# Expert rows gathered in two bounded passes, one for either half of the expert table, in an encoder block on eight cores

## The chip, the cores and the metric

The kernel runs on one Trainium2 chip, as one program on 8 cores. Every core has its own tensor engine (PE), vector engine (DVE), scalar engine (ACT), GpSimd (POOL), SyncE (SP) and 16 DMA engines. The metric is the device time of the slowest core, in microseconds (us), the median over runs.

## What is computed

The reference is one layer of an encoder block: two attention mixers, an output projection, and a feed-forward part with product-key experts. The last part is the one that the change touches. For each of 256 tokens and each of 8 heads it picks the best 16 of 16384 experts, reads one row `u` and one row `v` of 2048 floats for each, and sums:

```python
q = (xc @ w_query).reshape(PEER_CHUNK, PEER_HEADS, 2, PEER_KEY_DIM // 2)
s = jnp.einsum('chpk,pnk->chpn', q, sub_keys).astype(jnp.float32)
s1, i1 = lax.top_k(s[:, :, 0], PEER_TOPK)
s2, i2 = lax.top_k(s[:, :, 1], PEER_TOPK)
...
sc, ci = lax.top_k(cand, PEER_TOPK)
e = (jnp.take_along_axis(i1, ci // PEER_TOPK, axis=-1) * PEER_N_KEYS
     + jnp.take_along_axis(i2, ci % PEER_TOPK, axis=-1))
g = jax.nn.softmax(sc, axis=-1)
u = expert_u[e]
v = expert_v[e]
a = jax.nn.gelu(jnp.einsum('cd,chkd->chk', xc, u).astype(jnp.float32))
return jnp.einsum('chk,chkd->cd', (g * a).astype(xc.dtype), v)
```

## The kernel before

Each core owns 32 tokens. It first streams all weights of the layer once, in chunks of 1 MB and later in pairs of 2 MB, through a ring of eight places (`w_slot`, `w_pair`); SP issues about half of the chunks and POOL the others (L313, L409). This part fills the first 411 us of the span.

Then comes the expert part. A token has 8 x 16 = 128 expert rows, and a core so has 32 x 128 = 4096 of them. They come in 32 tiles (`TILES`) of 128 rows. One tile holds 16 rows of each of 4 heads for each of two tokens; rows 16j to 16j+15 of a tile are the 16 experts of one head of one token, best first. The host has laid `u` and `v` side by side, so that an expert row of `in_experts` has 4096 floats, 16 KB, and a tile has 2 MB. The row numbers lie in `expert`, one column of 128 for every tile; DVE writes them from PSUM in `take_experts` (L1018), for tiles 0 to 15 first (`idx_ready` 1) and later for 16 to 31. The tiles go through five places (`uv_slot`, `UV_RING = 5`), which lie over the weights' ring.

POOL issues the gathers in order (L477): for tile i it waits until the place is free, then issues one indirect DMA of 128 rows. The first five places come free as the last weights are used (`cut_used`, `chunk_used`), the later ones when PE has summed tile i-5 (`uv_used`). It does not wait for any landing; a landing adds 16 to `uv_landed` of that place. The last two tiles (`WHOLE = 30` and on) come in halves: `u` of 30, `u` of 31 (L483), `v` of 30 (L487), and `v` of 31 in two parts (L493).

For each tile PE spreads the token's vector to PSUM (L1432), DVE multiplies the `u` half with it and sums, in two pieces (the dot, L1066), ACT makes the weight (L709, L713), and PE adds the weighted `v` half into `mid` (L1445), which counts up `uv_used`. After tile 31 DVE adds the residual (L1080) and SP stores 256 KB.

Of the kernel before, what the change touches and what calls it, by code (L numbers as in the profile page):

```python
# [26 lines left out]
U32 = mybir.dt.uint32  # L27
ALU = mybir.AluOpType
# [4 lines left out]
P = 128  # L33
# [15 lines left out]
KEYS = 128  # L49
# [10 lines left out]
UV_RING = RING // 2 + 1  # L60
# [3 lines left out]
WAVES = 2  # L64
PAIRS = OWN // 2
# [57 lines left out]
gate1_exp gate1_den gate1_ready gate2_exp gate2_den gate2_ready  # L123
m_half m_other m_ready h2_ready x2g_ready ss2_ready ss2_done ln2_ready rstd2_ready
q2_ready x2_ready x_hi_ready x_rest_ready x_lo_ready x_lo2_ready xp_pool xp_ready sel_ready
top_step best_step decode_step best_shift routed e_ready e_spread idx_ready
g_exp g_sum_ready g_inv_ready g_ready g_wide_ready g_spread z_zeroed
bx_ready dot_done gelu_ready z_ready uv_used first_rows_done out_ready stored""".split()

# [1 line left out]
def block_kernel(nc, a, out):  # L131

    ctx = ExitStack()
    with ctx:
# [65 lines left out]
        g_sum, g_inv = place("g_sum", [P, WAVES]), place("g_inv", [P, WAVES])  # L200
        expert_f = place("expert_f", [P, WAVES, TOPK])
        expert = place("expert", [P, WAVES, PAIRS], U32)
        gate_t = place("gate_t", [P, WAVES, PAIRS, 2])
        last_rows = place("last_rows", [P, 2, SPLIT], U32)
        last_parts = place("last_parts", [P, 2], U32)
# [115 lines left out]
        def uv_of(i):  # L321

            assert N_CHUNKS % RING == 0
            return uv_slot[(i + UV_RING - 1) % UV_RING]

        def full(eng, name):

# [4 lines left out]
        def free_of(name):  # L332

            return turn_free[TURN[name] % 2]
# [41 lines left out]
        def _(pool):  # L376
# [82 lines left out]

            pool.wait_ge(ev["xp_pool"], 2 * GROUPS)  # L460
            half_rows = a["experts"].rearrange("n (b d) -> (n b) d", b=2)
            for i in range(TILES):
                wave, u = i // PAIRS, i % PAIRS
                if u == 0:

                    pool.wait_ge(ev["idx_ready"], wave + 1)
                if i == 0:

                    pool.wait_ge(ev["cut_used"], len(CUTS))
                elif i < UV_RING:  # L470

                    pool.wait_ge(chunk_used, N_CHUNKS - RING + 2 * i)
                else:

                    pool.wait_ge(ev["uv_used"], i - UV_RING + 1)
                if i < WHOLE:
                    pool.indirect_dma_start(uv_of(i)[:], None, a["experts"],  # L477
                                            bass.IndirectOffsetOnAxis(ap=expert[:, wave, u:u + 1], axis=0)) \
                        .then_inc(uv_landed[i % UV_RING], 16)
                else:  # L480
                    if i == WHOLE:
                        pool.wait_ge(ev["last_rows_ready"], 2)
                    pool.indirect_dma_start(uv_of(i)[:, 0:D], None, half_rows,  # L483
                                            bass.IndirectOffsetOnAxis(ap=last_rows[:, 0, i - WHOLE:i - WHOLE + 1], axis=0)) \
                        .then_inc(uv_landed[i % UV_RING], 16)
            for s in range(SPLIT - 1):
                pool.indirect_dma_start(uv_of(WHOLE + s)[:, D:2 * D], None, half_rows,  # L487
                                        bass.IndirectOffsetOnAxis(ap=last_rows[:, 1, s:s + 1], axis=0)) \
                    .then_inc(v_landed[s], 16)
# [233 lines left out]
        def _(dve):  # L723
# [291 lines left out]
            def take_experts(w):  # L1015

                bank = full(dve, f"E{w}")
                dve.tensor_copy(expert[:, w, :], bank[:, 0:PAIRS]).then_inc(ev["idx_ready"], 1)  # L1018
                if w == WAVES - 1:

                    for half in range(2):
                        dve.tensor_scalar(last_rows[:, half, :], bank[:, PAIRS - SPLIT:PAIRS], 2.0, float(half),
                                          ALU.mult, ALU.add).then_inc(ev["last_rows_ready"], 1)
                    for b in range(2):
                        dve.tensor_scalar(last_parts[:, b:b + 1], bank[:, PAIRS - 1:PAIRS], 4.0, 2.0 + b, ALU.mult, ALU.add) \
                            .then_inc(ev["last_parts_ready"], 1)
                    dve.wait_ge(ev["last_rows_ready"], 2)
                    dve.wait_ge(ev["last_parts_ready"], 2)
                dve.wait_ge(ev["idx_ready"], w + 1)
                dve.nop().then_inc(free_of(f"E{w}"), 1)  # L1030

                dve.wait_ge(ev["g_exp"], w + 1)
                dve.tensor_reduce(g_sum[:, w:w + 1], gates_e[:, w, :], AX.X, ALU.add).then_inc(ev["g_sum_ready"], 1)
                dve.wait_ge(ev["g_sum_ready"], w + 1)
                dve.reciprocal(g_inv[:, w:w + 1], g_sum[:, w:w + 1]).then_inc(ev["g_inv_ready"], 1)
                dve.wait_ge(ev["g_inv_ready"], w + 1)
                dve.tensor_scalar(gates_e[:, w, :], gates_e[:, w, :], g_inv[:, w:w + 1], None, ALU.mult).then_inc(ev["g_ready"], 1)
                dve.wait_ge(ev["g_ready"], w + 1)
                in_own_block(g_wide[:, w, :, :], gates_e[:, w, :]).then_inc(ev["g_wide_ready"], 1)
# [17 lines left out]

            for i in range(WAVES * PAIRS):
                dve.wait_ge(uv_landed[i % UV_RING], 16 * (i // UV_RING + 1))  # L1060
                for b in range(2):
                    half = slice(b * D // 2, (b + 1) * D // 2)
                    if i:
# [524 lines left out]
```

## Time and profile before

| | before |
|---|---|
| time, median of 2 runs | 618.99 us (618.09 to 619.89) |
| profiled execution, its own time | 620.61 us |
| its span on the slowest core (core 0) | 618.8 us; other cores 612.8 to 615.6 |
| busy: PE, DVE, ACT, POOL | 74%, 36%, 21%, 14% of the span |
| DMA, mean over the span | 331 GB/s, 204.71 MB in 21600 packets |
| DMA queue 0 (issued by POOL) | 121.64 MB |
| chain that ended last | DMA 55%, PE 35% |

The page cuts the span into 40 slices of 15.5 us; a digit is a busy share in tenths. "Idle before" is the time an engine stood still just ahead of an instruction, and the arrow names what ended it.

### The profile page before, as it was taken

The page shows a single profiled execution, that of the slowest core. Times are in us where ns is not written, and L with a number is a line of the kernel's source. Part 1 is how long each engine was busy: PE and PEld are TensorE (multiplying, and loading weights), DVE is VectorE, ACT ScalarE, POOL GpSimd, SP SyncE. Part 2 cuts the span into 40 slices and gives each one's busy share as a digit, 9 for nine tenths or more (in the row PEclk, how much of TensorE's full clock was granted, in tenths as well). Part 3 has the DMA queues.
Part 4 walks back from the last instruction along what each step waited for, and adds up shares of the span by engine and source line. Part 5 has one row for each costly group of instructions (what it writes and reads, how often), then busy time and mean ns, then how long its engine had stood idle before and what let it go on. Part 6 is the DMA issues. An engine that isn't in the chain of part 4 may idle for free.

```text
span 618.8 us, 6150 instructions; the slowest of 8 cores (612.8 to 618.8 us)
## 1 busy us (share of the span) xinstructions
PE 456.8 (74%) x2464; PEld 211.2 (34%) x2464; DVE 223.6 (36%) x402; ACT 130.0 (21%) x223; POOL 83.8 (14%) x119
## 2 busy tenths in 40 slices
PE   2939999799999998867447356566756676767676
PEld 1616565366656555532103002223212121211212
DVE  4503222262242757563100002052934334343435
ACT  5303112332232737441000003001201010101101
POOL 2400122201010012010000003020111111111120
PEclk9978888688888899997776776665566555556656
DMA  8999999999999999999999999989999999999995
GB/s 246 333 342 338 338 324 342 339 341 330 337 335 323 304 337 342 341 340 345 343 348 328 342 339 339 347 302 322 332 343 346 342 343 342 347 350 343 342 329 186
DMA packets 21600, 204.71 MB, mean 331 GB/s; under 512 B 2718, under 2 KB 3136, under 8 KB 4036
## 3 DMA queue, kind: packets, MB, share of 16 engines
q0 software_dynamic: 11376, 121.64, 57.4%
q1 hardware_dynamic: 10196, 82.68, 40.1%
q8 instruction: 19, 0.31, 0.2%
q14 instruction: 9, 0.07, 0.0%
HBM read 204.05 MB, written 0.26 MB: 330 GB/s over the span
## 4 chain that ended last, share of the span: by engine, by line
DMA 55%; PE 35%; issue 3%; DVE 2%; SPq 2%; ACT 1%; POOL 1%; POOLq 0%; DVEq 0%
DMA w_pair<-in_weights 32%; DMA uv_slot<-in_experts,expert 19%; PE kv L1115 12%; PE kv L1124 6%; PE side L1099 4%; DMA uv_slot<-in_experts,last_rows 3%; PE mid L1134 2%; PE kv L1432 2%; PE mid L1445 2%; PE kv L1099 2%; PE turn L1099 2%; PE kv L1385 1%; DVE w_lo L738 1%; SPq L367 1%; PE mid L1272 1%
## 5 line engine op out<-in xcount | busy, mean ns | idle before, releaser
L738 DVE TENSOR_TENSOR w_lo<-w_pair,w_hi 128x1024 fp32r<-128x1024 f32 x64 | 78.0, 1253 | 111.5 <-ACT w_hi L521 111.2
L1066 DVE CUSTOM_DVE_ANT_0 junk<-uv_slot,kv 128x1024 f32<-128x1024 f32 x64 | 75.6, 1218 | 113.9 <-DMA uv_slot<-in_experts,expert 95.6
L521 ACT ACTIVATE w_hi<-w_pair 128x1024 fp32r<-128x1024 f32 x64 | 65.9, 1053 | 111.9 <-DMA w_pair<-in_weights 104.1
L1115 PE MATMUL kv<-w_hi,tok_hi 128*128 128x512 f32 (+1 forms) x192 | 68.7, 442 | 3.2 <-ACT w_hi L521 3.1
L1115 PE MATMUL kv<-w_hi,tok_lo 128*128 128x512 f32 (+1 forms) x192 | 65.5, 426 | 0.0
L1445 PE MATMUL mid<-uv_slot,z 128*32 128x512 f32 x256 | 60.8, 1037 | 1.1 <-DMA uv_slot<-in_experts,last_rows 1.1
L1124 PE MATMUL kv<-w_lo,tok_hi 128*128 128x512 f32 (+1 forms) x192 | 59.5, 422 | 2.0 <-DVE w_lo L738 1.9
L1432 PE MATMUL kv<-xp,sel_high 96*128 96x512 f32 x64 | 36.6, 691 | 29.4 <-DVE dot L1066 29.4
L1432 PE MATMUL kv<-xp,sel_low 96*128 96x512 f32 x64 | 34.7, 660 | 26.3 <-DVE dot L1066 26.3
L477 POOL DMA_INDIRECT uv_slot<-in_experts,expert x30 | 28.2, 940 | 163.4 <-PE mid L1445 129.4
L409 POOL DMA_DIRECT2D w_pair<-in_weights x36 | 19.5, 541 | 194.3 <-PE side L1099 82.1
L1115 PEld LDWEIGHTS kv<-w_hi,tok_hi 128*128 128x128 f32 (+1 forms) x192 | 36.4, 201 | 26.9 <-issue 18.1
L709 ACT ACTIVATE act_t<-dot 128x1 f32<-128x1 f32 x32 | 9.4, 295 | 160.6 <-DVE dot L1066 160.6
L1115 PEld LDWEIGHTS kv<-w_hi,tok_lo 128*128 128x128 f32 (+1 forms) x192 | 38.8, 202 | 10.9
L1124 PEld LDWEIGHTS kv<-w_lo,tok_hi 128*128 128x128 f32 (+1 forms) x192 | 37.4, 198 | 14.6 <-DVE w_lo L738 5.0
L1099 PE MATMUL side<-w_pair,tok_f 128*32 128x512 f32 x256 | 36.5, 680 | 4.2 <-DMA w_pair<-in_weights 4.2
L1099 PE MATMUL kv<-w_pair,m_t 128*32 128x512 f32 x128 | 24.4, 881 | 20.0 <-DMA w_pair<-in_weights 20.0
L1432 PEld LDWEIGHTS kv<-xp,sel_high 96*128 96x128 f32 x64 | 15.7, 302 | 66.3 <-DVE dot L1066 66.3
L1099 PE MATMUL kv<-w_pair,o_t 128*32 128x512 f32 x128 | 22.6, 829 | 20.7 <-DMA w_pair<-in_weights 20.7
L1385 PE MATMUL kv<-w_pair,x_t 128*32 128x256 f32 x256 | 24.7, 552 | 16.9 <-DMA w_pair<-in_weights 16.9
L1134 PE MATMUL mid<-w_pair,tok_f 128*32 128x256 f32 x256 | 21.8, 470 | 20.7 <-DVE tok_lo L754 11.3
L1432 PEld LDWEIGHTS kv<-xp,sel_low 96*128 96x128 f32 x64 | 15.0, 289 | 56.1 <-DVE dot L1066 55.9
(233 smaller groups left out, 300.5 us busy)
## 6 DMA issues: line engine op xcount, KB each, us to landing
w_pair<-in_weights SPq DMA_DIRECT2D x44, 1024.0 KB, 17.7
w_pair<-in_weights POOLq DMA_DIRECT2D x36, 1024.0 KB, 15.6
w_pair<-in_weights SPq DMA_DIRECT2D x16, 2048.0 KB, 21.6
w_pair<-in_weights POOLq DMA_DIRECT2D x8, 2048.0 KB, 21.0
hid<-in_hid SPq DMA_DIRECT2D x4, 544.0 KB, 10.4
uv_slot<-in_experts,expert POOLq DMA_INDIRECT x30, 24.4
out_h<-out_sb SPq DMA_DIRECT2D x1, 256.0 KB, 2.0
rpb<-in_rpb SPq DMA_DIRECT2D x1, 224.0 KB
```

What stands on the lines that cost most here:

```text
L409: pool.dma_start(w_slot[n % RING][:], a["weights"][n]).then_inc(pool_landed[n % RING // 2], 16)
L477: pool.indirect_dma_start(uv_of(i)[:], None, a["experts"], bass.IndirectOffsetOnAxis(ap=expert[:, wave, u:u + 1], axis=0)) \
L521: act.activation(w_hi[i % SPLITS][:], w_slot[n % RING][:, first:first + 1024], ACT.Copy).then_inc(ev["hi_ready"], 1)
L738: dve.tensor_tensor(w_lo[i % SPLITS][:], w_slot[n % RING][:, first:first + 1024], w_hi[i % SPLITS][:].bitcast(F32), ALU.subtract).then_inc ...
L1066: dve.tensor_tensor_reduce(junk[:, half], uv_of(i)[:, half], kv[:, half], 1.0, 0.0, ALU.mult, ALU.add, dot[:, i, b:b + 1]).then_inc(ev["do ...
L1099: ins = pe.matmul(bank[g * OWN:(g + 1) * OWN, :], lhs, w[:, g * GC:(g + 1) * GC], start=first, stop=last, skip_group_check=True)
L1115: ins = pe.matmul(kv[0:size, base + 512 * h:base + 512 * (h + 1)], tok[:, k, first:first + size], hi[:, 512 * h:512 * (h + 1)], start=k == ...
L1124: ins = pe.matmul(kv[0:size, base + 512 * h:base + 512 * (h + 1)], tok_hi[:, k, first:first + size], lo[:, 512 * h:512 * (h + 1)], start=F ...
L1134: ins = pe.matmul(mid[g * OWN:(g + 1) * OWN, 0:256], tok_f[:, k, 1, :], w[:, 1024 * c + 256 * g:1024 * c + 256 * (g + 1)], start=k == 0, s ...
L1385: ins = pe.matmul(query[wave][g * OWN:(g + 1) * OWN, :], x2_t[:, k % 4, k // 4 * OWN:(k // 4 + 1) * OWN], w[:, 1024 * c + 256 * g:1024 * c ...
L1432: ins = pe.matmul(kv[:, g * GC:(g + 1) * GC], pair, xp[:, g * GC:(g + 1) * GC], start=True, stop=True)
L1445: ins = pe.matmul(mid[g * OWN:(g + 1) * OWN, :], z[:, i % Z_RING, OWN - 1 - u:2 * OWN - 1 - u], uv_of(i)[:, D + g * GC:D + (g + 1) * GC], ...
```

## The change

DVE's wait for tile i now asks for both counts (`gathered`). The two last tiles are gathered as before. `upper` is made by two more small DVE operations for each wave.

```diff
+        low_mark = place("low_mark", [P, PAIRS])
+        upper = place("upper", [P, WAVES, PAIRS], U32)
...
+        def gathered(i):
+
+            return sum(32 if m < WHOLE else 16 for m in range(i % UV_RING, i + 1, UV_RING))
...
-            for i in range(TILES):
+            last_row = KEYS * KEYS - 1
+            def lower_rows(i):
+
                 wave, u = i // PAIRS, i % PAIRS
                 if u == 0:
 
                     pool.wait_ge(ev["idx_ready"], wave + 1)
+                    pool.wait_ge(ev["upper_ready"], wave + 1)
...
                 if i < WHOLE:
                     pool.indirect_dma_start(uv_of(i)[:], None, a["experts"],
-                                            bass.IndirectOffsetOnAxis(ap=expert[:, wave, u:u + 1], axis=0)) \
+                                            bass.IndirectOffsetOnAxis(ap=expert[:, wave, u:u + 1], axis=0),
+                                            bounds_check=last_row // 2, oob_is_err=False) \
                         .then_inc(uv_landed[i % UV_RING], 16)
...
+            def upper_rows(i):
+
+                pool.wait_ge(uv_landed[i % UV_RING], gathered(i) - 16)
+                pool.indirect_dma_start(uv_of(i)[:], None, a["experts"],
+                                        bass.IndirectOffsetOnAxis(ap=upper[:, i // PAIRS, i % PAIRS:i % PAIRS + 1], axis=0),
+                                        bounds_check=last_row, oob_is_err=False) \
+                    .then_inc(uv_landed[i % UV_RING], 16)
+
+            lower_rows(0)
+            for i in range(1, TILES):
+                lower_rows(i)
+                if i <= WHOLE:
+                    upper_rows(i - 1)
...
+                if w:
+                    dve.wait_ge(ev["upper_ready"], w)
+                dve.tensor_scalar(low_mark[:], bank[:, 0:PAIRS], float(KEYS * KEYS // 2), float(KEYS * KEYS), ALU.is_lt, ALU.mult) \
+                    .then_inc(ev["low_marked"], 1)
+                dve.wait_ge(ev["low_marked"], w + 1)
+                dve.tensor_tensor(upper[:, w, :], bank[:, 0:PAIRS], low_mark[:], ALU.add).then_inc(ev["upper_ready"], 1)
...
-                dve.wait_ge(uv_landed[i % UV_RING], 16 * (i // UV_RING + 1))
+                dve.wait_ge(uv_landed[i % UV_RING], gathered(i))
```

POOL's queue at the start of the expert part, before the change: one gather a tile, and waits only for a free place (`uv_slot_63` is the place of tile 0, 59 to 62 those of tiles 1 to 4).

```order
81 L477 DMA uv_slot_63<-in_experts,expert 128x4096 [waits cut_used,idx_ready,xp_pool]
82 L477 DMA uv_slot_59<-in_experts,expert 128x4096 [waits chunk_used]
83 L477 DMA uv_slot_60<-in_experts,expert 128x4096 [waits chunk_used]
84 L477 DMA uv_slot_61<-in_experts,expert 128x4096 [waits chunk_used]
85 L477 DMA uv_slot_62<-in_experts,expert 128x4096 [waits chunk_used]
86 L477 DMA uv_slot_63<-in_experts,expert 128x4096 [waits uv_used]
```

The same place of POOL's queue after the change:

```order
81 L486 DMA uv_slot_63<-in_experts,expert 128x4096 [waits upper_ready,cut_used,idx_ready,xp_pool]
82 L486 DMA uv_slot_59<-in_experts,expert 128x4096 [waits chunk_used]
83 L500 DMA uv_slot_63<-in_experts,upper 128x4096 [waits uv_landed0]
84 L486 DMA uv_slot_60<-in_experts,expert 128x4096 [waits chunk_used]
85 L500 DMA uv_slot_59<-in_experts,upper 128x4096 [waits uv_landed1]
86 L486 DMA uv_slot_61<-in_experts,expert 128x4096 [waits chunk_used]
87 L500 DMA uv_slot_60<-in_experts,upper 128x4096 [waits uv_landed2]
```

Between two first gathers there now stands a second gather of the tile before, with a wait for a landing; every later gather of the queue stands behind that wait.

POOL's queue where the whole tiles end, after the change (before it, rows L477, L483, L483, L487, L493, L493 follow each other there):

```order
138 L486 DMA uv_slot_62<-in_experts,expert 128x4096 [waits uv_used]
139 L500 DMA uv_slot_61<-in_experts,upper 128x4096 [waits uv_landed3]
140 L493 DMA uv_slot_59<-in_experts,last_rows 128x2048 [waits last_rows_ready,uv_used]
```

Then, in the same queue:

```order
141 L500 DMA uv_slot_62<-in_experts,upper 128x4096 [waits uv_landed4]
142 L493 DMA uv_slot_59<-in_experts,last_rows 128x2048 [waits uv_used]
143 L511 DMA uv_slot_63<-in_experts,last_rows 128x2048
144 L517 DMA uv_slot_59<-in_experts,last_parts 128x1024 [waits last_parts_ready]
145 L517 DMA uv_slot_59<-in_experts,last_parts 128x1024
```

The last second gather, that of tile 29, stands between the `u` halves of tiles 30 and 31; the three `v` gathers at the end are where they were.

## Rows read from the trace of the kernel before

**Rows 1.** The page's 40 slices: DMA busy share in tenths, and GB/s.

```profile
DMA  8999999999999999999999999989999999999995
GB/s 246 333 342 338 338 324 342 339 341 330 337 335 323 304 337 342 341 340 345 343 348 328 342 339 339 347 302 322 332 343 346 342 343 342 347 350 343 342 329 186
```

**Rows 2.** Stretches of the span: engines' busy time, clock, DMA share, GB/s.

```profile
core 0: us, PE busy (x) PEld busy (x) DVE busy (x) ACT busy (x) POOL busy (x), PEclk, DMA share, GB/s
408.00:410.00 2.00, 1.12 (x13) 0.24 (x6) 1.72 (x5) 0.14 (x1) 0.00 (x0) 0.50 0.95 360
410.00:412.00 2.00, 2.00 (x18) 0.89 (x18) 1.09 (x5) 0.07 (x1) 0.55 (x1) 0.50 0.49 188
412.00:414.00 2.00, 1.66 (x14) 0.90 (x14) 0.19 (x1) 0.00 (x0) 1.43 (x2) 0.50 0.79 188
...
450.00:500.00 50.00, 32.36 (x96) 8.95 (x96) 19.72 (x33) 4.74 (x16) 7.56 (x9) 0.57 1.00 344
...
550.00:600.00 50.00, 34.12 (x100) 9.52 (x98) 19.48 (x34) 5.33 (x18) 9.37 (x10) 0.57 0.99 341
```

**Rows 3.** Waits of DVE between 426 and 610 us: total, times, longest.

```profile
DVE junk L1066 <- DMA uv_slot<-in_experts,expert: 95.6, 26, 4.5
```

**Rows 4.** Order of time on all engines around one tile (start, us, engine, line).

```profile
505.06 0.94 POOL L477 DMA_INDIRECT uv_slot<-in_experts,expert  x1 [4.19 <-PE mid L1445]
505.89 1.22 DVE L1066 CUSTOM_DVE_ANT_0 junk<-uv_slot,kv 128x1024 f32<-128x1024 f32 x1 [4.27 <-DMA uv_slot<-in_experts,expert]
...
509.47 1.93 PE L1445 MATMUL mid<-uv_slot,z 128*32 128x512 f32 x8
511.70 0.94 POOL L477 DMA_INDIRECT uv_slot<-in_experts,expert  x1 [5.70 <-PE mid L1445]
512.14 1.22 DVE L1066 CUSTOM_DVE_ANT_0 junk<-uv_slot,kv 128x1024 f32<-128x1024 f32 x1 [3.88 <-DMA uv_slot<-in_experts,expert]
```

**Rows 5.** The tile `uv_slot` at L477: the gathers, and their time to landing.

```profile
L477 POOL DMA_INDIRECT uv_slot<-in_experts,expert x30: 936/937/1011, 411.4 to 578.3; - x30
...
DMA to landing us min/median/max: 13.2/24.4/26.6
```

**Rows 6.** POOL's first gathers in order of time.

```profile
411.45 1.01 POOL L477 DMA_INDIRECT uv_slot<-in_experts,expert  x1 [23.82 <-issue]
412.77 0.96 POOL L477 DMA_INDIRECT uv_slot<-in_experts,expert  x1 [0.30 <-issue]
414.04 0.94 POOL L477 DMA_INDIRECT uv_slot<-in_experts,expert  x1 [0.30 <-issue]
417.04 0.94 POOL L477 DMA_INDIRECT uv_slot<-in_experts,expert  x1 [2.07 <-PE kv L1385]
425.46 0.94 POOL L477 DMA_INDIRECT uv_slot<-in_experts,expert  x1 [7.47 <-PE kv L1385]
```

**Rows 7.** DVE where the row numbers are written, in order of time.

```profile
410.44 0.17 DVE L1018 CAST expert<-turn 128x16 uint32<-128x16 f32 x1 [0.61 <-PE turn L1407]
410.76 0.17 DVE L1033 TENSOR_REDUCE g_sum<-gates_e 128x1 f32<-128x16 f32 x1
```

**Rows 8.** POOL's waits between 450 and 600 us.

```profile
POOL uv_slot L477 <- PE mid L1445: 110.1, 22, 5.9
```

**Rows 9.** DMA issues of the page: KB each, median us to landing.

```profile
out_h<-out_sb SPq DMA_DIRECT2D x1, 256.0 KB, 2.0
...
gain<-in_gain SPq DMA_DIRECT2D x1, 8.0 KB, 2.2
```

**Rows 10.** The end of the chain that ended last (start, us, what).

```profile
591.84 19.52 DMA uv_slot<-in_experts,last_rows
611.35 0.14 issue
611.49 3.40 PE mid L1445 x14
614.89 0.02 issue
614.92 0.68 DVE out_sb L1080
```

More of the change, by code:

```diff
@@ L125 @@
 q2_ready x2_ready x_hi_ready x_rest_ready x_lo_ready x_lo2_ready xp_pool xp_ready sel_ready
-top_step best_step decode_step best_shift routed e_ready e_spread idx_ready
+top_step best_step decode_step best_shift routed e_ready e_spread idx_ready low_marked upper_ready
 g_exp g_sum_ready g_inv_ready g_ready g_wide_ready g_spread z_zeroed
@@ L1029, in take_experts @@
                 dve.wait_ge(ev["idx_ready"], w + 1)
+                dve.wait_ge(ev["upper_ready"], w + 1)
                 dve.nop().then_inc(free_of(f"E{w}"), 1)
```

## The prediction

> **What bounds the kernel now.** I read the page's 40 slices first. The DMA share is 9 tenths in nearly every slice and the rate stands at 320 to 350 GB/s from one end to the other [rows 1]. The kernel is a stream of bytes; the engines follow. The stretches tell the same of the expert part: share 1.00 at 344 GB/s from 450 to 500 us, 0.99 at 341 late in the stage, while DVE is busy for 19.7 of 50 us there [rows 2]. The waits say what that means for a tile: DVE's dot stood still 26 times, 95.6 us in all, for a landing of expert rows [rows 3]. So in this stage the time is the bytes over the rate, and whatever keeps a DMA engine without work costs its time in full; work on POOL, DVE or PE costs nothing until it does that.
>
> One tile is 128 rows of 16 KB, 2.097 MB. At 344 GB/s that is 6.1 us a tile; with 16 engines and 8 rows for each, one row occupies an engine for 6.1/8 = 0.76 us.
>
> How much cover is there? A gather lands 24.4 us after it was issued [rows 5]. That is four tiles of queued rows (24.4/6.1) ahead of every engine. Behind a landing, tile i needs 5.8 us until its place is free: dot at 505.89, sum at 509.47, next gather at 511.70 [rows 4]. POOL's waits are waits for this (110.1 us, 22 times) and for nothing else [rows 8]. The slack of the queue is thus four tiles now, and an engine that runs some microseconds behind the others hurts nobody.
>
> **The change, part by part.**
>
> *Bytes.* Every expert row is in exactly one of the two halves, so the rows moved are the same 128 a tile, if a row that is left out moves nothing. No row of the trace shows a gather with a bound. From below a left-out row costs nothing; from above it costs as much as a row that is moved: 30 tiles x 128 rows left out / 16 engines x 0.76 us = 182 us. I take nothing, since leaving out is what the operation is for, and keep the 182 us as a rival.
>
> *POOL.* 30 more gathers. One holds POOL 0.94 us, and the next follows 0.30 us later [rows 6]. 30 x 1.24 = 37 us, against 110.1 us of idle POOL in 450 to 600 alone [rows 8]. In a tile's 6.1 us POOL now has 2.5 us of issuing. Nothing by itself. Without that cover (a bounded gather of over 3 us) POOL would be the bound; the nearest rows, 30 gathers without a bound, all lie between 0.936 and 1.011 us [rows 5].
>
> *DVE.* Two operations of 128x16 a wave, like the cast of 0.17 us at 410.44; the next operation of the kind starts 0.32 us after it [rows 7]. Tile 0's first gather now waits for both, so it starts some 0.5 us later than 411.45. At that moment the DMA engines are already running dry (share 0.49 in 410 to 412, 0.79 in 412 to 414 [rows 2]), since the weights are in and the first gather has not begun. So this 0.5 us is lost in full: **+0.5 us**. In wave 1 the same pair lies under a full queue: nothing.
>
> *The new wait.* This is the part that matters. POOL's order is L0, L1, (L0 landed) U0, L2, (L1 landed) U1, L3, and so on, where L and U are the first and second gather of a tile. Queued behind each wait are U(i) and every later gather. The wait for a free place is no longer the last one to end: when L(i) has landed, tile i-3 was whole about 1.5 tiles, 9 us, earlier, and it needs 5.8 us until it is summed. What ends last is the landing. And at the moment when L(i) lands, all that is queued is U(i-1) and L(i+1): about 128 rows, 6.1 us, one tile where there were four.
>
> Refilling takes a round trip: POOL's 0.94 us, then the way to the engines. The nearest rows to an empty queue are the two small transfers that land 2.0 and 2.2 us after issue [rows 9]; I take 2.2 us until the first row of U(i) moves. If the 16 engines were in step, 6.1 us of queued rows would cover 2.2 us, and the loss would be zero: that is the lower end. The upper end is that nothing is queued and each of 30 tiles pays the trip and the issue, 3.1 us: 94 us.
>
> They are not in step, because the halves are not spread evenly. Half of the rows are under 8192 (the keys are random), so one engine has 8 rows of a tile in either gather together, but 4 +- 1.4 in L alone if rows fall independently. When the slowest of 16 engines finishes L(i), it has moved some 3.5 rows more than the mean one had to. All engines have moved as many by then, if they go at one pace. An engine whose L(i) and L(i+1) hold together b rows (mean 8, deviation 2) then has b - 3.5 rows left, 4.5 on average, and needs 2.9 (2.2/0.76) to last through the trip. Going through the binomial terms of b = 6, 5, 4 and 3 or less (0.122, 0.067, 0.028, 0.011, short by 0.4, 1.4, 2.4 and 2.9 rows) gives 0.24 rows, 0.18 us for each engine and tile. The 16 experts of a head come sorted and often share their first key, which decides the half; clumped rows make the deviation nearer 3, and the same sum gives about 0.6 rows, 0.45 us. Against that, an idle engine leaves its share of the rate to others: 360 GB/s was reached in 408 to 410 us, where 344 is usual [rows 2]. I choose 0.25 us a tile, near the lower figure: 28 tiles in steady state x 0.25 = **+7 us**.
>
> *The start.* Before, three tiles are queued by 415 us, a fourth at 417 [rows 6]. Now POOL has L0 and L1, one tile, until L0 has landed at about 412 + 2.2 + 4 x 0.76 = 417.2. L1 lasts 3 us more on an engine in step, and U0 arrives 2.2 us later. A slowest engine 1 to 2 us behind breaks this: **+1.5 us**.
>
> *The end.* U29 stands between the `u` halves of tiles 30 and 31, the last three gathers are unchanged, and the chain after the last landing (611.35 to the end) is as before [rows 10]. Nothing.
>
> *Order.* A tile is whole 1 MB, 3 us, later in the stream than before, as L of the next one goes ahead. The stream's end does not move by that.
>
> Sum: 0.5 + 7 + 1.5 = +9 us. The profiled span is 618.8 us and the median of the runs 618.99, the same within a fifth of a microsecond, so the forecast is **628 us**, 1.5% slower. About 2%, 12.4 us, is what a measurement of this kernel can tell from no change.
>
> A rule on the other side of this sum: the Trainium skill, "DMA: Bandwidth & Descriptors", section "Rules for kernel authors", advises against two transfers to disjoint halves of the partitions, as both go over the same 16 engines one after the other. By it nothing can be won here; the trace agrees so far as all gathers show one rate.
>
> **The rivals.**
>
> *B, the queue holds (0.15).* The mean engine has 3.4 us of rows left when it needs 2.2. If halves fall evenly on engines, or the others take up all that an idle one leaves, only the start counts: 619 to 621 us, say 620.
>
> *C, engines run dry at every tile (0.30).* The place is POOL's wait for L(i). The round trip is longer than 2.2 us (a bounded gather may hold POOL longer), or engines are further apart than one row's worth. From about 3.4 us of trip plus lag, the mean engine is idle in each tile, no longer the unlucky one. At 0.7 us a tile: 28 x 0.7 + 2 = 21.6 us, 641 us. It decides for "slower" from 0.37 us a tile on (10.4/28). For it speaks that a landing counts the slowest of 16; against it that 128 rows are queued.
>
> *F, the whole trip of every second gather shows (0.03).* 29 x 2.2 = 64 us, 683 us. Against it speak the 6.1 us that are queued. The Trainium skill, "DMA: Bandwidth & Descriptors", section "Anatomy of one DMA — SWDGE (gpsimd) path", puts a fixed cost of about 2.0 us on every DMA beside its bytes; by that figure, as an estimate, 60 us if nothing were queued behind.
>
> *D, left-out rows take a moved row's time (0.03).* 182 + 9 us: 810 us. This is also the case that the change does not do what it says.
>
> *E, the stream gets faster (0.07).* Fewer rows at once, all of one half of the table, could let a row pass quicker. At the 360 GB/s of 408 to 410 us [rows 2] instead of 342, the 63 MB of whole tiles take 175 instead of 184 us: 610 us. It needs that the rate, not the engines, is the limit, and that it depends on how rows are picked; against it, the stage's rate is that of the plain weight loads [rows 1]. 0.02 of this goes beyond 2%.
>
> **How the numbers follow.** Forecast 0.42 (622 to 631), B 0.15, C 0.30, F 0.03, D 0.03, E 0.07. Within 2%: 0.42 + 0.15 + 0.05 = 0.62. Slower: 0.30 + 0.03 + 0.03 = 0.36. Faster: 0.02. The range 617 to 645 leaves out D, F, most of E and the upper quarter of C, about 0.2. The likeliest case's own range is 622 to 631.
>
> **What would show it.** Right: from 415 to 605 us the DMA share falls from 0.99 to some 0.95 and the rate to about 328 GB/s; the time from issue to landing falls from 24.4 to 7 to 12 us; POOL waits for a landing at the second gathers, no longer for PE at the first; 60 whole-tile gathers at about 0.94 us; bytes unchanged at 204.7 MB. Wrong: a share still at 0.99 (B); a rate under 315 GB/s (C); more bytes or packets' time (D); a gather on POOL far over 1 us; a rate above 350 (E). The step I trust least is the 0.25 us a tile.

## The result, and the profile after

| | before | after |
|---|---|---|
| time, median of 2 runs | 618.99 us | 650.47 us (649.93 to 651.02) |
| ratio to before | | 1.0506, interval 1.0486 to 1.0527 |
| span of the profiled execution, slowest core | 618.8 us (core 0) | 648.1 us (core 7); others 638.2 to 646.4 |
| DMA packets, bytes | 21600, 204.71 MB | 25921, 204.73 MB |
| POOL busy | 14% | 18% |

The kernel is 31.5 us slower, 5.1%. The forecast was 628 us, its range 617 to 645: the direction was right, the size too small by a factor of 3.5 (9 us forecast, 31.5 measured), and the time fell outside the range, past the rival that was called "engines run dry at every tile" (641 us).

The page's slices of the kernel after answer to [rows 1]. Up to slice 25 the DMA row reads as before; in the expert part it falls from 9 to 6, 7 and 8, and the rate from about 343 to between 246 and 326 GB/s.

```profile
DMA  8999999999999999999999999678998799898984
GB/s 234 331 342 337 341 336 337 342 337 335 339 340 339 343 340 334 343 337 345 339 346 339 334 344 334 246 252 283 326 311 299 263 322 309 278 300 282 326 302 170
DMA packets 25921, 204.73 MB, mean 316 GB/s; under 512 B 7038, under 2 KB 7456, under 8 KB 8356
```

The stretches of core 7 answer to [rows 2] (engines' busy time, clock, DMA share, GB/s).

```profile
core 7: us, PE busy (x) PEld busy (x) DVE busy (x) ACT busy (x) POOL busy (x), PEclk, DMA share, GB/s
410.00:412.00 2.00, 1.14 (x10) 0.71 (x14) 0.19 (x1) 0.00 (x0) 1.65 (x2) 0.50 0.78 172
412.00:414.00 2.00, 2.00 (x24) 0.94 (x20) 0.00 (x0) 0.00 (x0) 0.00 (x0) 0.50 0.54 164
414.00:420.00 6.00, 2.26 (x28) 0.83 (x24) 0.00 (x0) 0.00 (x0) 0.00 (x0) 0.78 0.74 309
420.00:426.00 6.00, 4.27 (x34) 2.00 (x25) 0.00 (x0) 2.14 (x3) 3.96 (x4) 0.81 0.45 145
426.00:600.00 174.00, 101.04 (x292) 29.87 (x292) 66.33 (x144) 16.99 (x51) 47.68 (x48) 0.54 0.88 296
```

From 426 to 600 us the share is 0.88 at 296 GB/s; before, the eight cores stood at 0.99 to 1.00 and 340 to 342 there. The lowest share is at the start: 0.45 at 145 GB/s from 420 to 426 us on this core.

The gathers and their landings answer to [rows 5] and [rows 6].

```profile
L486 POOL DMA_INDIRECT uv_slot<-in_experts,expert x30: 986/990/1082, 409.6 to 609.4; - x30
L500 POOL DMA_INDIRECT uv_slot<-in_experts,upper x30: 984/988/1230, 420.6 to 622.7; - x30
...
DMA to landing us min/median/max: 7.9/11.5/15.7
```

POOL's first gathers in order of time (start, us):

```profile
409.55 1.08 POOL L486 DMA_INDIRECT uv_slot<-in_experts,expert  x1 [26.32 <-issue]
410.91 1.02 POOL L486 DMA_INDIRECT uv_slot<-in_experts,expert  x1 [0.27 <-issue]
420.62 0.99 POOL L500 DMA_INDIRECT uv_slot<-in_experts,upper  x1 [8.70 <-PE kv L1416]
```

A gather now lands 11.5 us after its issue where it was 24.4: far fewer rows stand queued. "L" is the first gather of a tile and "U" the second, as in the prediction. POOL issued L0 at 409.55 and could issue U0 only at 420.62. The arrow of that row names PE, but U0 waits for nothing but L0's landing; the trace has the last increments of that landing at 419.8 us, 0.8 us ahead of U0.

POOL's waits on the kernel after between 430 and 630 us answer to [rows 8], and DVE's between 426 and 640 us to [rows 3].

```profile
POOL uv_slot L500 <- DMA uv_slot<-in_experts,expert: 136.4, 28, 10.6
```

```profile
DVE junk L1097 <- DMA uv_slot<-in_experts,upper: 143.8, 30, 19.2
```

POOL no longer waits for a place that PE frees; it waits 28 times for a landing. DVE waits 143.8 us for rows; 19.2 of them stand ahead of tile 0, where the kernel before stood 16.1 us and the profile names PE. Without that wait it is 124.6 us against 95.6, 29 us more.

### The profile page after: what moved, and what is told of

It is laid out like the page before. It is cut to its first block, busy times and chain, and to the rows that moved or that the text cites. A ratio compares the mean times of both kernels' runs of the same rounds, so it can differ in the third digit from the quotient of the medians.

```text
span 648.1 us, 6245 instructions; the slowest of 8 cores (638.2 to 648.1 us)
## 1 busy us (share of the span) xinstructions
PE 444.8 (69%) x2464; PEld 200.8 (31%) x2464; DVE 224.0 (35%) x406; ACT 129.5 (20%) x223; POOL 113.6 (18%) x149
## 2 busy tenths in 40 slices
DMA packets 25921, 204.73 MB, mean 316 GB/s; under 512 B 7038, under 2 KB 7456, under 8 KB 8356
## 4 chain that ended last, share of the span: by engine, by line
DMA 69%; PE 20%; issue 4%; POOL 3%; SPq 2%; DVE 1%; ACT 1%; POOLq 0%; DVEq 0%; ACTq 0%
DMA w_pair<-in_weights 41%; DMA uv_slot<-in_experts,expert 26%; PE kv L1146 7%; PE kv L1155 3%; POOL uv_slot L500 2%; PE side L1130 2%; PE kv L1130 2%; PE mid L1165 2%; DMA uv_slot<-in_experts,upper 2%; PE turn L1130 1%; PE kv L1416 1%; DVE w_lo L762 1%; SPq L373 1%; ACT w_hi L545 1%; SPq L364 1%
## 5 line engine op out<-in xcount | busy, mean ns | idle before, releaser
L1097 DVE CUSTOM_DVE_ANT_0 junk<-uv_slot,kv 128x1024 f32<-128x1024 f32 x64 | 75.6, 1219 | 145.9 <-DMA uv_slot<-in_experts,upper 143.8
L1146 PE MATMUL kv<-w_hi,tok_hi 128*128 128x512 f32 (+1 forms) x192 | 65.6, 424 | 5.7 <-ACT w_hi L545 5.6
L1146 PE MATMUL kv<-w_hi,tok_lo 128*128 128x512 f32 (+1 forms) x192 | 62.2, 406 | 0.0
L1155 PE MATMUL kv<-w_lo,tok_hi 128*128 128x512 f32 (+1 forms) x192 | 56.4, 402 | 4.5 <-DVE w_lo L762 4.4
L1476 PE MATMUL mid<-uv_slot,z 128*32 128x512 f32 x256 | 58.3, 1003 | 1.4 <-ACT z L737 1.4
L500 POOL DMA_INDIRECT uv_slot<-in_experts,upper x30 | 29.9, 996 | 145.4 <-DMA uv_slot<-in_experts,expert 136.4
L1146 PEld LDWEIGHTS kv<-w_hi,tok_hi 128*128 128x128 f32 (+1 forms) x192 | 33.9, 189 | 29.3 <-issue 18.7
L1155 PEld LDWEIGHTS kv<-w_lo,tok_hi 128*128 128x128 f32 (+1 forms) x192 | 33.9, 180 | 18.2 <-DVE w_lo L762 9.0
L1146 PEld LDWEIGHTS kv<-w_hi,tok_lo 128*128 128x128 f32 (+1 forms) x192 | 36.0, 188 | 10.8
L1130 PE MATMUL side<-w_pair,tok_f 128*32 128x512 f32 x256 | 32.9, 612 | 9.1 <-DMA w_pair<-in_weights 9.1
L1130 PE MATMUL kv<-w_pair,o_t 128*32 128x512 f32 x128 | 26.3, 952 | 18.4 <-DMA w_pair<-in_weights 18.4
L1416 PE MATMUL kv<-w_pair,x_t 128*32 128x256 f32 x256 | 24.8, 551 | 19.2 <-DMA w_pair<-in_weights 19.2
```

What stands on the lines that cost most here:

```text
L500: pool.indirect_dma_start(uv_of(i)[:], None, a["experts"], bass.IndirectOffsetOnAxis(ap=upper[:, i // PAIRS, i % PAIRS:i % PAIRS + 1], axi ...
L1097: dve.tensor_tensor_reduce(junk[:, half], uv_of(i)[:, half], kv[:, half], 1.0, 0.0, ALU.mult, ALU.add, dot[:, i, b:b + 1]).then_inc(ev["do ...
L1130: ins = pe.matmul(bank[g * OWN:(g + 1) * OWN, :], lhs, w[:, g * GC:(g + 1) * GC], start=first, stop=last, skip_group_check=True)
L1146: ins = pe.matmul(kv[0:size, base + 512 * h:base + 512 * (h + 1)], tok[:, k, first:first + size], hi[:, 512 * h:512 * (h + 1)], start=k == ...
L1155: ins = pe.matmul(kv[0:size, base + 512 * h:base + 512 * (h + 1)], tok_hi[:, k, first:first + size], lo[:, 512 * h:512 * (h + 1)], start=F ...
L1416: ins = pe.matmul(query[wave][g * OWN:(g + 1) * OWN, :], x2_t[:, k % 4, k // 4 * OWN:(k // 4 + 1) * OWN], w[:, 1024 * c + 256 * g:1024 * c ...
```

## The experiments

Every ratio below is to the kernel before, run beside it on the same chip; that kernel's median lay between 616.9 and 626.0 us in the four studies, so the ratios compare and the bare times do not. A difference in microseconds is the ratio less one, times that median. After the first result the first theory was: the 16 DMA engines get uneven numbers of rows in L, and with one tile of queued rows that is not covered. Its rivals were the shallow queue by itself (with even engines), and a cost of the bounded gathers or of their number.

### Two gathers, the wait, and the depth, each with even engines

**Two gathers, no bound, no wait.** All 128 rows of a tile come as 128 `u` halves, then 128 `v` halves; the wait for the landing is dropped.

```diff
-                dve.tensor_copy(expert[:, w, :], bank[:, 0:PAIRS]).then_inc(ev["idx_ready"], 1)
+                dve.tensor_scalar(expert[:, w, :], bank[:, 0:PAIRS], 2.0, 0.0, ALU.mult, ALU.add).then_inc(ev["idx_ready"], 1)
+                dve.tensor_scalar(upper[:, w, :], bank[:, 0:PAIRS], 2.0, 1.0, ALU.mult, ALU.add).then_inc(ev["upper_ready"], 1)
...
-                    pool.indirect_dma_start(uv_of(i)[:], None, a["experts"],
+                    pool.indirect_dma_start(uv_of(i)[:, 0:D], None, half_rows,
...
-                pool.wait_ge(uv_landed[i % UV_RING], gathered(i) - 16)
-                pool.indirect_dma_start(uv_of(i)[:], None, a["experts"],
+                pool.indirect_dma_start(uv_of(i)[:, D:2 * D], None, half_rows,
```

> Every whole tile comes in two gathers of 128 half rows (8 KB each): the u halves, then the v halves of the tile before; no bound, no wait for a landing. This is the doubled number of gathers alone. Theory 1 (halves are uneven over the DMA engines), theory 2 (one queued tile is too little, as the engines do not keep step) and theory 3 (the bounded gathers cost something themselves): all say no loss, 618 to 623 us. If two gathers as such cost what was lost, it is near 650.

Measured: ratio 1.0088 (1.0062 to 1.0114), 5.5 us. More than any theory said. Gathering twice, and in rows of 8 KB, costs something by itself; why was not taken further.

**The same with the wait.** Only the `wait_ge` line is back.

> The same two gathers of half rows, with the wait of the changed kernel: the second one only after the first has landed. Every engine has exactly half of its bytes in either gather, and nothing is bounded or left out. Theory 1 (uneven halves): 620 to 627 us. Theory 2 (one tile queued is too little by itself): 640 to 650 us. Theory 3 (bounds): 620 to 627 us.

Measured: ratio 1.0131 (1.0083 to 1.0179), 8.2 us. The wait adds 2.7 us to the version without it, which is not clear of the two intervals, and the whole is a quarter of the changed kernel's loss. The shallow queue by itself (640 to 650 us expected) is out as the cause of the whole.

**Bounded gathers, every other row.** Which gather brings a row goes by its place in the tile and no longer by its number. `odd_row` is 1 in its two columns for even and odd places, and both bounds are 16383.

```diff
+                    dve.tensor_scalar(place_off[:], odd_row[:], float(KEYS * KEYS), None, ALU.mult).then_inc(ev["low_marked"], 1)
...
+                dve.tensor_scalar(expert[:, w, :], bank[:, 0:PAIRS], place_off[:, 1:2], None, ALU.add).then_inc(ev["idx_ready"], 1)
+                dve.tensor_scalar(upper[:, w, :], bank[:, 0:PAIRS], place_off[:, 0:1], None, ALU.add).then_inc(ev["upper_ready"], 1)
```

> Bounded gathers as in the changed kernel, but which rows are left out goes by the place in the tile: even places in the first, odd places in the second. If an engine moves neighbouring rows of a tile, each has 4 and 4. Theory 1 (uneven halves): 620 to 628 us. Theory 2: 640 to 650 us. Theory 3 (bounded gathers cost): 645 to 652 us, as changed.

Measured: ratio 1.0117 (1.0066 to 1.0168), 7.3 us. This kernel has every part of the change: 60 bounded gathers, half of the rows left out of each, the wait, the order. Only the unevenness is gone, and with it three quarters of the loss.

**Whole tiles, one tile queued.** On the kernel before; tile i waits for the landing of tile i-2.

```diff
+                if i >= 2:
+                    pool.wait_ge(uv_landed[(i - 2) % UV_RING], 16 * ((i - 2) // UV_RING + 1))
```

> The kernel before, whole-tile gathers, but tile i is issued only when tile i-2 has landed, so that at that moment one tile, exactly 8 rows for each engine, is queued, which is the changed kernel's cover without its unevenness. Theory 1 (uneven halves): 619 to 626 us. Theory 2 (depth by itself): 635 to 650 us. Theory 3: 619 to 626 us.

Measured: ratio 1.0086 (1.0058 to 1.0113), 5.4 us. Core 2, 426 to 600 us:

```profile
426.00:600.00 174.00, 115.66 (x366) 34.56 (x358) 74.05 (x154) 20.90 (x60) 25.75 (x28) 0.56 0.99 332
```

The share stayed at 0.98 to 1.00 on all eight cores, so next to none of this loss is idle engines in that stretch.

**Whole tiles, two tiles queued.** The same with `i - 3`.

> As one_tile_queued (which was 5.4 us above the kernel before), but tile i waits for the landing of tile i-3, so that two tiles stand queued. If what one_tile_queued lost was engines running dry, this loses 0 to 2 us. If the wait for a landing costs in another way, it stays at 4 us or more.

Measured: ratio 1.0012 (0.9997 to 1.0027). With even engines one queued tile costs 5 us and two cost nothing, where the kernel before has four.

**A bound that leaves nothing out**, on the kernel before:

```diff
+                                            bounds_check=KEYS * KEYS - 1, oob_is_err=False) \
```

> The kernel before with a bound on each whole-tile gather that leaves nothing out. POOL should hold each 0.99 instead of 0.94 us. All theories but theory 3: 0 to 1 us above the kernel before. Theory 3 (a bounded gather costs something in the DMA engines): 5 us or more.

Measured: ratio 1.0004 (0.9994 to 1.0014). The gathers of this kernel:

```profile
L477 POOL DMA_INDIRECT uv_slot<-in_experts,expert x30: 988/989/1128, 406.5 to 574.4; - x30
```

A bounded gather holds POOL 0.99 us instead of 0.94, and nothing else changes.

**The kernel before, unchanged**, for its trace in this study:

> The kernel before, unchanged, so that its trace on this chip stands beside the others: ratio 1.00. If the plain stream is slower on this chip (624 to 626 us was measured beside the first studies, 619 at first), the rate in the expert part should be 336 to 340 GB/s at a DMA share of 0.99, against 341 to 344 in the first trace.

Ratio 1.0003 (0.9985 to 1.0020), 617.07 us. The plain stream was not slower on this chip, and the rate was 342 GB/s, not the 336 to 340 expected for that case:

```profile
426.00:600.00 174.00, 119.67 (x355) 34.29 (x353) 78.36 (x163) 20.07 (x62) 28.09 (x30) 0.55 0.99 342
```

### How uneven, and over which engines

**The changed kernel again**, beside the next three:

> The changed kernel, on the same chip and beside the same runs of the kernel before as the next three. 1.050 of the time before, as first measured, so about 31 us above it.

Ratio 1.0489 (1.0429 to 1.0549), 30.6 us.

**Blocks of 16.** As every_other, with the existing `own_half` in place of `odd_row`: L brings places 0-15, 32-47 and so on.

> As every_other, but the first gather brings places 0-15, 32-47, 64-79, 96-111 of a tile and the second the others. Theory 1 (loss goes with unevenness over engines): if an engine moves 8 neighbouring rows, or four and four that lie 32 apart, half of the engines have all 8 rows in the first gather and the others none, so the loss is at least that of the changed kernel, 25 to 60 us above the kernel before. If rows go round the engines one by one (place modulo 16), each has 4 and 4 and the loss is 5 to 10 us. Theory 2 (the wait alone) says 5 to 10 us in every case.

Measured: ratio 1.0332 (1.0274 to 1.0390), 20.8 us, under the 25 to 60 expected. On its slowest core (core 3, 426 to 600 us):

```profile
426.00:600.00 174.00, 103.16 (x302) 30.97 (x302) 67.22 (x143) 18.75 (x53) 50.48 (x51) 0.57 0.97 305
```

The share stands at 0.96 to 0.99 over the eight cores, and the rate at 302 to 322 GB/s: in this stretch the rows are slower, and the engines hardly idle.

**Blocks of 32.** The same with `pick`: L brings places 0-31 and 64-95.

> The first gather brings places 0-31 and 64-95 of a tile, the second the others. If an engine moves 8 neighbouring rows, it is again all or none: 25 to 60 us above the kernel before. If an engine moves four rows and four that lie 32 apart, or every sixteenth row, it has 4 and 4: 5 to 10 us above. Together with blocks_of_16 this tells which rows share an engine.

Measured: ratio 1.0124 (1.0064 to 1.0183), 7.8 us, as good as every other place (7.3).

The pair narrows down which rows share an engine. Eight neighbouring places would have made both slow, every sixteenth place both quick. An engine that moves four neighbours and four more that lie 32 further makes the first slow and the second quick, and that is what was measured. The Trainium skill, "DMA: Bandwidth & Descriptors", section "The descriptor swizzle", gives this very layout for a transfer to 128 partitions; these two runs agree with it for a gather. Only which places go first differs between the two, and the loss goes from 7.8 to 20.8 us. Still, all-or-none with a steady alternation costs less than the changed kernel's 30.6, where the numbers jump from tile to tile.

**Mixed bits.** The row's gather goes by whether bits 0 and 7 of its number differ.

```diff
+                dve.tensor_scalar(shifted[:], whole_e[:], 7, None, ALU.logical_shift_right).then_inc(ev["low_marked"], 1)
...
+                dve.tensor_tensor(shifted[:], shifted[:], whole_e[:], ALU.bitwise_xor).then_inc(ev["low_marked"], 1)
...
+                dve.tensor_scalar(shifted[:], shifted[:], 1, None, ALU.bitwise_and).then_inc(ev["low_marked"], 1)
```

> The changed kernel, but a row goes to the first or second gather by whether bits 0 and 7 of its number differ, not by the half of the table. That takes the clumps away that sorted experts make: with rows of a tile placed on engines as blocks_of_16 and blocks_of_32 suggest, the router's own numbers give a deviation of 1.4 rows for an engine and first gather, against 1.9 with halves of the table, and 4 on average in both. Seven small DVE operations more ahead of the first gather cost 1 to 2 us. Theory 1 with clumps: 12 to 20 us above the kernel before, clearly under the changed kernel's 31. Rival (any split by the data costs the same, as each leaves out rows unevenly): 28 us or more.

Measured: ratio 1.0421 (1.0397 to 1.0446), 26.0 us. Neither side was met. Without the clumps 4.6 us of 30.6 are gone, more than the rival allows; but rows that fall independently still cost some 17 us over the even split, 1.5 us for the DVE operations taken off. So most of the loss comes from random numbers as such, and the step that called those 0.18 us a tile was wrong, not only the choice for clumps. The run bears on one more rival: in the changed kernel each gather reads one half of the table, here both read all of it. Whatever that costs is within the same 4.6 us.

**How far apart the engines are.** A landing is 16 increments of the place's semaphore, and the traces keep the time of each, though not the engine's name. Read as one for each engine, they show the spread. The table has the time from the first to the last increment (median from 426 to 600 us, all cores, of the places whose increments are all recorded), the mean DMA share and rate of the eight cores, and the loss.

| run | first to last, L | first to last, U | share 414 to 426 | share 426 to 600 | GB/s 426 to 600 | loss, us |
|---|---|---|---|---|---|---|
| kernel before | 5.6 | | 0.99 | 0.99 | 342 | |
| one_tile_queued | 1.5 | | 0.92 | 0.99 | 331 | 5.4 |
| every_other | 1.4 | 1.6 | 0.71 | 1.00 | 326 | 7.3 |
| blocks_of_32 | 1.5 | 1.5 | 0.71 | 1.00 | 326 | 7.8 |
| blocks_of_16 | 3.0 | 6.0 | 0.51 | 0.97 | 311 | 20.8 |
| mixed_bits | 5.4 | 4.5 | 0.73 | 0.92 | 312 | 26.0 |
| changed kernel | 5.8 | 5.2 | 0.67 | 0.89 | 302 | 31.5 |
| six_places_two_behind (below) | 8.4 | 7.4 | 0.87 | 0.98 | 332 | 11.0 |

Four tiles deep, the engines of the kernel before are as far apart as those of the changed one, and it costs nothing. With one tile queued, a wait holds evenly loaded engines within 1.4 to 1.8 us (the last in u_then_v_waited); with random halves they stay nearly 6 us apart. In the changed kernel share and rate fell alike (to 0.89 and 0.88 of before), so its loss is idle engines; in the even versions the share is full and the rows are slower.

### Depth against unevenness

**The second gather two tiles behind.**

```diff
             lower_rows(0)
-            for i in range(1, TILES):
+            lower_rows(1)
+            for i in range(2, TILES):
                 lower_rows(i)
-                if i <= WHOLE:
-                    upper_rows(i - 1)
+                upper_rows(i - 2)
```

> The changed kernel with its second gather issued two tiles behind the first instead of one (order L0, L1, L2, U0, L3, U1): at a landing two tiles are queued instead of one. Theory 1 says that queued rows cover unevenness: loss falls from 31 to 5 to 15 us above the kernel before. Rival: the five places now bind, since a tile is whole later and its place comes free later, and the loss stays at 20 us or more.

Measured: ratio 1.0434 (1.0380 to 1.0488), 27.2 us: the rival's side. POOL's waits between 430 and 630 us name what took over:

```profile
POOL uv_slot L486 <- PE mid L1476: 112.7, 22, 9.9
```

A tile is whole later, so its place comes free later, and five places do not let the queue grow. That left depth untested, so two more kernels have a sixth place. It lies over memory that is free by then; the dot's unused product goes to a smaller tile.

**Six places, the order unchanged.**

```diff
-UV_RING = RING // 2 + 1
+UV_RING = RING // 2 + 2
...
-        junk = place("junk", [P, D], at=at_tok)
+        junk = place("junk", [P, D // 2])
...
-                    if i:
-                        dve.wait_ge(ev["dot_done"], 2 * i - 1 + b)
+                    if i or b:
+                        dve.wait_ge(ev["dot_done"], 2 * i + b)
```

> The changed kernel with six places for tiles instead of five (the sixth over memory that is free by then; the dot's unused product goes to a smaller tile, with one more wait between its two pieces). POOL waited for landings and not for places in the changed kernel, so a sixth place alone changes little: 28 to 33 us above the kernel before. If places were what bound, it falls below 20.

Measured: ratio 1.0489 (1.0457 to 1.0521), 30.3 us. Places did not bind the changed kernel.

**Six places, second gather two behind.** Both edits.

> Six places, and the second gather two tiles behind the first, so that two tiles are queued at a landing and places bind less than in second_two_behind. If queued rows cover the unevenness: 8 to 20 us above the kernel before, and the DMA share in the expert part back to 0.93 or more. If depth is not the matter: 26 us or more.

Measured: ratio 1.0177 (1.0160 to 1.0194), 11.0 us. Two thirds of the loss is gone with the same bytes, the same 60 bounded gathers and the same uneven rows. Its stretch from 426 to 600 us (core 3; columns as above) and POOL's waits from 430 to 630 us:

```profile
426.00:600.00 174.00, 107.38 (x319) 32.83 (x320) 75.65 (x155) 18.68 (x57) 52.54 (x54) 0.55 0.97 327
```

```profile
POOL uv_slot L501 <- DMA uv_slot<-in_experts,expert: 76.2, 21, 7.2
POOL uv_slot L487 <- PE mid L1477: 28.6, 13, 4.2
```

The share is back at 0.97, and the waits for a landing fell from 133.8 us in six_places to 76.2.

```profile
POOL uv_slot L501 <- DMA uv_slot<-in_experts,expert: 133.8, 28, 7.6
```

**A longer way round.** POOL clears a spare tile between the landing and U.

```diff
                 pool.wait_ge(uv_landed[i % UV_RING], gathered(i) - 16)
+                pool.memset(spare[:], 0.0).then_inc(ev["z_zeroed"], 1)
+                pool.wait_ge(ev["z_zeroed"], i + 2)
```

> The changed kernel, but after each landing POOL clears a spare 128x1024 tile (0.95 us) before it issues the second gather, so that the way from a landing to the next rows is 1.0 us longer. If engines run dry in nearly every tile, each of the 30 waits costs most of it: 15 to 30 us more than the changed kernel, 45 to 60 above the kernel before. If the loss has another cause, as places or the rows' own speed: 0 to 5 us more.

Measured: ratio 1.0569 (1.0551 to 1.0587), 35.3 us, against 30.3 for six_places beside it, which stands for the changed kernel here (1.0489 both). From a landing to the start of U go 1.79 us where six_places has 0.75 (both near 600 us in the chain that ended last). 30 trips, each 1.0 us longer, cost 5 us in all, a sixth of what they add. That is the upper edge of the second expectation (0 to 5 us more), far from the first (15 to 30). That kernel's POOL waits for landings, 430 to 630 us:

```profile
POOL spare L502 <- DMA uv_slot<-in_experts,expert: 90.4, 28, 8.0
```

They shrank from 136.4 us in the changed kernel to 90.4: POOL came later, and found the landing nearer.

## Why the prediction was wrong, step by step

**What bounds the kernel** was right: the stream of bytes did, and the whole loss lies in the stretch where the DMA share fell, 0.99 to 0.88 from 426 us on and more at the start. The four tiles of slack [rows 5] were right as a reading too.

**Bytes**: right, a left-out row costs nothing that shows. The packets rose by 4321: 30 more gathers bring 30 x 16 = 480 completions, and 30 x 128 = 3840 rows left out make the other 3840; all are under 512 B (2718 to 7038), and the bytes rose by 0.02 MB. Rival D is refuted. every_other has all of these packets and 7.3 us of loss.

**POOL** and **DVE**: right. 0.99 us a gather, 30 more of them, and POOL was idle for more than 136 us all the same. From the write of the row numbers to the first gather go 1.50 us (408.05 to 409.55) instead of 1.01, the 0.5 us forecast.

**The new wait**: right in kind, and this is the step that failed: its term of 0.25 us a tile, 7 us in all. The landing does end last (136.4 us in 28 waits), the queue does hold about one tile (11.5 us from issue to landing for two half gathers in turn). But the term measured (31.5 - 4.4)/28 = 0.97 us, 27 us in all, with 4.4 us for the start as below. Its working, part by part:

- *The choice of the low figure.* The sum gave 0.18 us for independent rows and 0.45 for clumped ones, and 0.25 was chosen on the ground that idle engines leave their rate to others. They did not: the rate fell from 342 to 302 GB/s on the mean of the cores, as far as the share. Even the high figure is under half of what came.
- *The surplus of the slowest*, 3.5 rows, was about right. The last increment of L's landing comes 3.0 us behind the middle of the 16 in the changed kernel and 2.6 us in mixed_bits, 3.9 and 3.4 rows of 0.76 us.
- *Independent rows.* mixed_bits has the spread that the sum was made for, and lost 0.6 to 0.7 us a tile more than the even split: (26.0 - 7.3)/28, less up to 1.5 us for its DVE operations, an estimate (1.7 us from 406.13 to the end of the last one, where the changed kernel has 0.5). The sum says 0.18. With 3.9 rows and the deviation of 2.7 that the router's numbers give for two gathers (1.9 for one, in the expectation of mixed_bits), it gives some 0.4 us for the changed kernel, an estimate, where 0.97 came. So the form of the sum is off, and not only its inputs. It starts every landing with engines abreast, and carries nothing over from the tile before; that this is what it lacks is argued and not shown.
- *What the time is made of.* The working priced the round trip (2.2 us against the rows left). The trip was about that long. From L0's landing to U0 go 0.8 us, and on core 3, where U0 went out at 417.01, the engines stood nearly still until 418 and were moving again before 420:

```profile
417.00:418.00 1.00, 0.61 (x2) 0.29 (x2) 0.00 (x0) 0.29 (x2) 0.98 (x1) 0.70 0.08 33
418.00:420.00 2.00, 1.64 (x8) 1.12 (x8) 0.00 (x0) 1.50 (x2) 0.99 (x1) 1.00 0.73 172
```

But a trip 1.0 us longer cost only 0.17 us (longer_trip). The reading that fits is that the slowest engine sets the pace and does not run dry itself, while the others have used up the one tile they had and wait for its landing. The spreads above bear it out; no view names the single engine.

**The start**: 2.0 us forecast (0.5 + 1.5), 4.4 measured. The same stretches of the kernel before, beside those of after above:

```profile
414.00:420.00 6.00, 2.73 (x28) 0.98 (x20) 0.00 (x0) 0.00 (x0) 1.88 (x2) 0.78 0.92 339
420.00:426.00 6.00, 3.89 (x33) 1.64 (x34) 0.00 (x0) 0.47 (x1) 0.54 (x1) 0.50 1.00 311
```

By the shares, 414 to 426 us lost 6 x 0.08 = 0.5 us of DMA time before and 6 x 0.26 + 6 x 0.55 = 4.9 us after, on core 7: some 4.4 us (3.9 on the mean of the eight cores). What failed is the premise that the weights are in by 411 us. They still land behind that, in both kernels (chain that ended last, 395 to 430 us; before, then after):

```profile
399.21 22.26 DMA w_pair<-in_weights
395.64 22.99 DMA w_pair<-in_weights
```

The last of them is in at 421.47 us before and 418.62 after, so L0 stands behind them and lands some 10 us after its issue, not 5. The share of 0.49 that the prediction read as dry engines is core 0's alone; from 410 to 414 us the other seven stood at 0.94 to 1.02. Uneven halves are not the cause here: from L0 to U0 go 10.7 to 12.7 us on the eight cores of the changed kernel, and 10.4 to 12.2 in every_other, whose start loses 3.4 us by the shares.

**The rivals**: C had the mechanism, the place and the sign (a rate under 315 GB/s), and the measured loss of 31.5 us is half as much again as its price. Of its two conditions, a long trip or engines far apart, the second is what the runs show. B was refuted by the share. F, the whole trip at every tile, was refuted by longer_trip, where a longer trip costs a sixth of what it adds. E did not happen: no kernel with halves of the table moved faster than plain gathers.

**The range** had left out the upper part of C; against C was held that 128 rows stand queued. 128 rows are 8 for each engine only if they are spread so. **The end** was taken as nothing, and no run isolates it.

**Open.** Two gathers without any wait cost 5.5 us (u_then_v_free). The even versions lose some 3.4 of their 7 to 8 us at the start, and the rest at a DMA share of 0.99 to 1.00, so in slower rows and not in idle engines. On every_other (core 0, 426 to 600 us):

```profile
426.00:600.00 174.00, 111.93 (x320) 32.78 (x320) 73.40 (x154) 18.77 (x57) 51.84 (x52) 0.52 0.99 322
```

The trace of the kernel before was not taken on that chip, so how much of the 322 GB/s is the chip's is not known, and what slows the rows was not found. In the changed kernel the rows were not slower, so its loss is not the even version's loss plus a part for unevenness. The changed kernel without its wait was not tried; it would show directly whether uneven halves cost anything where nothing waits for a landing.

None of the versions beats the kernel before.

## What to carry to other kernels

When a transfer is split so that the second part waits for the first, count what is queued for the least loaded DMA engine and not for all 16 together, and count the surplus of the fullest one. In a stream bound by bytes, data that decides which rows come first makes the engines uneven at every step; here one queued tile cost 31 us with random halves, 7 us with even ones, and two queued tiles with places to spare brought 31 down to 11. A wait for a landing cost nothing here only with even engines and two tiles behind it; whether POOL then takes a microsecond more matters little (5 us over 30 tiles).

## What the runs showed of the hardware

- A row left out by the bound of a gather still makes a packet of under 512 B, one for each (3840 of them), with no bytes to speak of; a bound makes the gather hold POOL 0.99 us instead of 0.94.
- Which rows of a 128-row gather share a DMA engine can be narrowed down by two timings: splitting by blocks of 16 places cost 20.8 us, by blocks of 32 cost 7.8 us.
- The 16 increments of a gather's landing show how far apart the engines are: 5.6 us with four tiles queued, 1.5 us when every gather waits for the landing two tiles back.
- With even engines, one queued tile of 2 MB was not quite enough (ratio 1.0086, at a DMA share still of 0.98 to 1.00) and two were (1.0012).
